# Where the delta rule enters the projection: five steps earlier in a table of orders

## The chip, the cores and the metric

The kernel runs on one core of a Trainium2 chip. The metric is the device time of one execution in microseconds (us). TensorE is called PE in the profile, VectorE DVE, ScalarE ACT, GpSimd POOL and SyncE SP; PEld are TensorE's weight loads.

## What is computed

Two layers of a streaming encoder, for 1024 prompt tokens and 8 x 16 sample tokens at once. Each layer norms its input, modulates it by a vector that a small matrix product makes from a condition (adaLN), and projects it with one combined matrix. Three mixers then share the columns; a second half with a gated convolution and two large products closes the layer and is not touched here.

```python
h = rms_norm(x, norm1_g) * (1 + scale1) + shift1
u = h @ w_in
gdn_out = gdn_mixer(...)      # convolution, then the gated delta rule in chunks of 64
att = dsa_prompt(...)         # indexer scores, the 256 best keys, softmax attention
ssm_out = ssd_mixer(...)      # convolution, then a state-space scan
x = x + gate1 * (concatenate([gdn_out, att, ssm_out]) @ w_out)
```

The delta rule of a chunk solves a triangular system of 64 rows (`triangular_solve` in `_gdn_chunk`), and carries a state from chunk to chunk. The 256 best keys of a query are found here by bisection on the bits of a threshold.

## The kernel before

Every engine's program is written out by hand, with semaphores between them; each engine works its instructions in the order in which they are written. Between the norm and the output product of a layer, the work is cut into lanes. A lane is a Python generator on each engine that has a part in it, and each `yield` ends a step. One list, `order`, says in which order the lanes take steps, and it is the same for PE, DVE, ACT and SP: `advance(lanes)` (line 500) walks through it and calls the lane's next step; a name for which an engine has no lane is passed over. POOL has a program of its own without lanes.

The lanes, with the letters of the table:

- **D**, the projection: 24 tiles of 128 output columns (`D_TILES`), nine steps each (`DH = 9`) and two closing steps, 218 in all. On PE (line 867) eight steps have two 128x512 float32 matmuls each, and the ninth, called the closing step here, eight 128x128 ones for the sample tokens. In the trace a float32 matmul shows as two instructions, so a plain step is 4 of them. ACT empties the accumulators (lines 1707 to 1731); of a convolution tile DVE does the taps (lines 2364 to 2385), ACT then a silu over 1152 columns (line 1571), and POOL stores the tile to `scr` in DRAM (line 3085). Tiles 4 to 9 of the list are q, k and v of the delta rule; tiles 10 and 11 are its output gate, which have a silu and no convolution.
- **I**, the indexer, 38 steps; **A**, a part of the modulation, 25 steps, in layer 0 alone (lines 801 and 810 on PE, 2059 on DVE).
- **B**, the bisection, 111 steps. A round is three steps: DVE makes candidates and counts four score tiles (line 2227), ACT counts three more with a sign pass each (line 1760), DVE settles the bit. After 32 rounds, 14 steps make the masks on DVE (lines 2311 to 2330).
- **G**, the delta rule, 124 steps: four pairs of 128-token tiles with 27 steps each, then the sample tile with 16. A pair has five steps of preparation (lines 997 to 1040 on PE: decay rows in the first; sums for the norms of q and k in the second, L1010, which needs ACT's squares, L1797, of the loaded q and k), ten steps that build the inverse in five doublings (lines 1049, 1056 and 1060; ACT copies between, line 1822; DVE updates, line 2051), and twelve chunk steps with the state (lines 1081 to 1100). SP loads q, k and v from `scr` (line 658) and the gates (line 662); the first load waits for the store of tile 9, and the gates for the stores of tiles 10 and 11.
- **T**, the softmax attention, 36 steps (lines 1283 to 1347 on PE); **S**, the state-space scan.

The steps of one stretch of the list are spread evenly by `weave`:

```python
D_A = 12 * DH
D_I = D_A - DH - I_HOPS
B_A = 40
G_D = 92
order = weave(D=DH) + weave(D=I_HOPS, I=I_HOPS) + weave(D=D_I, A=A_HOPS, B=B_A) + \
    weave(D=D_HOPS - D_A, G=G_D, B=B_HOPS - B_A) + weave(G=G_HOPS - G_D, T=T_HOPS) + weave(S=S_HOPS)
```

So the third stretch has 61 steps of D with 25 of A and 40 of B; the fourth 110 of D with 92 of G and 71 of B; the fifth 32 of G with 36 of T.

Of the kernel before, what the change touches and what calls it, by code (L numbers as in the profile page):

```python
# [46 lines left out]
ND, DH = len(D_TILES), 9  # L47
# [25 lines left out]
def weave(**counts):  # L73

    total = sum(counts.values())
    made, out = dict.fromkeys(counts, 0), []
    for i in range(total):
        name = max(counts, key=lambda k: counts[k] * (i + 1) - made[k] * total)
        made[name] += 1
        out.append(name)  # L80
    return out
# [86 lines left out]
def build(nc, a):  # L168
# [3 lines left out]
    with ctx:  # L172
# [308 lines left out]
        def down_w(d):  # L481
# [8 lines left out]
        A_HOPS = 3 * ADA_P + 1  # L490
        B_HOPS = 3 * 32 + 1 + 14
        D_HOPS = ND * DH + D_TAIL
        D_A = 12 * DH
        D_I = D_A - DH - I_HOPS
        B_A = 40
        G_D = 92
        order = weave(D=DH) + weave(D=I_HOPS, I=I_HOPS) + weave(D=D_I, A=A_HOPS, B=B_A) + \
            weave(D=D_HOPS - D_A, G=G_D, B=B_HOPS - B_A) + weave(G=G_HOPS - G_D, T=T_HOPS) + weave(S=S_HOPS)

# [2748 lines left out]
```

How the kernel before makes its waits and increments, by code:

```python
        @block.sync  # L559
# [12 lines left out]
                def load_w(n, src, width=1024):  # L572
                    r = l * R_ALL + n
                    if r == 0:
                        sp.wait_ge(*ada_rows.at(0, 1))
                    if r >= 4:
                        sp.wait_ge(*ring_freed(r - 4))
                    sp.dma_start(ring[:, r % 4, 0:width], src).then_inc(*w_loaded[r % 4].up())
# [7 lines left out]
                def load_ada(i):  # L586
                    if i >= 2:
                        sp.wait_ge(*ada_rows.at(0, 4 + i - 1))
                    for j in range(4):
                        sp.dma_start(ada_w[i % 2][j], a["w_ada"][0, (4 + i) * 4 + j]).then_inc(*ada_loaded[i % 2].up())
# [1 line left out]
                def load_ada_next(i):  # L592
                    sp.wait_ge(*ada_rows.at(0, 4 + ADA_P + i))
                    for j in range(4):
                        sp.dma_start(ada_f[j], a["w_ada"][1, i * 4 + j]).then_inc(*ada_next_in.up())
                def load_kidx(c):
                    for r in range(2):
                        src = a["kidx"][l].rearrange("p (b r) s -> p b r s", r=2)
                        sp.dma_start(kbuf[HALF[r]], src[HALF[r], :, r, c * 512:(c + 1) * 512]).then_inc(*kidx_in.up())
                if l == 1:
                    sp.wait_ge(*ff_used.at(l - 1, 8 * NF))
                    sp.dma_start(par[:, :], a["par"][l]).then_inc(*params_in.up())
                for n in range(4):
                    load_pos(n)
```

## Time and profile before

| | |
|---|---|
| median of three runs | 4184.43 us (4180.91 to 4187.42) |
| profiled execution | 4182.27 us, span 4179.8 us |
| PE, DVE, ACT busy in the span | 3958.8, 2237.8, 1082.9 us |
| layer 0: third, fourth, fifth stretch of the list, about | 261 to 391, 391 to 747, 747 to 950 us |
| layer 1: the same | 2340 to 2452, 2452 to 2808, 2808 to 3012 us |

Times of the trace count from the start of the span. A row of the timeline is one instruction or several equal ones that follow each other. A bracket at its end is the idle time of the engine before it and what ended it. PEclk is the granted clock of PE as a share of 2.4 GHz; it has two levels, 1.0 and 0.5, and a stretch shows their mean.

### The profile page before, as it was taken

Reading aid. Unit: us, or ns where it says so; the run is one execution under the profiler, and the core shown is the slowest. Engines: PE = TensorE matmul, PEld = TensorE weight load, DVE = VectorE, ACT = ScalarE, POOL = GpSimd, SP = SyncE. Lnnn points to the kernel's source line nnn. Section 1 sums busy time; section 2 is a strip of 40 time slices with the busy share of each in tenths; the row PEclk is TensorE's granted clock in tenths of the full one; section 3 lists DMA queues with packets and bytes.
Section 4 is the critical chain, followed back from the end, with each engine's and each line's share of the span. In section 5 each row is a group of like instructions: output and inputs, shape, how many; then the busy total and the mean of one; then the engine's idle time right before and its main releaser. Section 6 shows DMA issues by size and latency. Waiting matters only on the chain.

```text
span 4179.8 us, 54686 instructions
## 1 busy us (share of the span) xinstructions
PE 3958.8 (95%) x21234; PEld 2221.1 (53%) x21264; DVE 2237.8 (54%) x4580; ACT 1082.9 (26%) x2250; POOL 66.7 (2%) x124
## 2 busy tenths in 40 slices
PE   6999998889999999999999999979899999999997
PEld 3545554567555555545555455546675555555553
DVE  3256667546355444554542576674463554445446
ACT  2246553334210000000022465524341100000001
POOL 0000000000000000000000000000000000000000
PEclk9999999999999999999999999989999999999998
DMA  6234111323322231120132121122323111101111
GB/s 226 75 129 141 46 57 44 114 90 126 106 76 91 95 118 61 41 86 31 42 119 82 50 78 50 59 80 106 112 74 121 36 41 41 41 31 67 60 36 61
DMA packets 128066, 327.94 MB, mean 78 GB/s; under 512 B 10816, under 2 KB 61696, under 8 KB 121280
## 3 DMA queue, kind: packets, MB, share of 16 engines
q1 hardware_dynamic: 107968, 268.79, 18.5%
q0 software_dynamic: 9792, 35.86, 2.2%
q10 hardware_dynamic: 10048, 19.80, 1.6%
q8 instruction: 168, 2.75, 0.3%
q14 instruction: 90, 0.74, 0.1%
HBM read 261.42 MB, written 54.47 MB: 76 GB/s over the span
## 4 chain that ended last, share of the span: by engine, by line
PE 80%; DVE 11%; DVEq 3%; ACT 2%; issue 2%; ACTq 1%; DMA 0%; SPq 0%
PE PS L1407 36%; PE PS L867 11%; PE PS L1151 5%; PE PS L1430 4%; DVE big L2048 3%; PE PS L852 2%; DVE big L2051 2%; DVE big L2227 2%; PE PS L976 2%; PE PS L1318 2%; PE PS L1500 1%; DVE hT L2051 1%; PE PS L801 1%; PE PS L1338 1%; PE PS L905 1%
## 5 line engine op out<-in xcount | busy, mean ns | idle before, releaser
L867 PE MATMUL PS<-hT,ring 128*128 128x512 f32 (+1 forms) x2304 | 831.9, 505 | 2.7 <-ACTq L1726 2.7
L867 PEld LDWEIGHTS PS<-hT,ring 128*128 128x128 f32 x2304 | 366.5, 193 | 319.2 <-issue 302.8
L1407 PE MATMUL PS<-hT,ring 128*128 128x512 f32 x832 | 367.5, 593 | 5.6 <-issue 5.6
L1407 PE MATMUL PS<-xT 128*128 128x512 f32 x704 | 309.9, 592 | 3.4 <-DVEq L2804 2.7
L1407 PE MATMUL PS<-hT,xT 128*128 128x512 f32 x704 | 310.8, 594 | 0.0
L1407 PEld LDWEIGHTS PS<-hT,ring 128*128 128x128 f32 x832 | 157.1, 190 | 205.1 <-issue 204.9
L1760 ACT ACTIVATE big<-xT,tk 128x896 bf16<-128x896 f32 (+2 forms) x192 | 231.7, 1207 | 55.4 <-DVEq L2244 43.7
L2227 DVE TENSOR_SCALAR_CACHE_REDUCE big<-xT,tk 128x384 bf16<-128x384 f32 (+5 forms) x262 | 215.1, 821 | 25.8 <-issue 0.5
L1151 PE MATMUL PS<-big,ring 128*128 128x512 f32 x512 | 227.0, 592 | 0.0
L1407 PEld LDWEIGHTS PS<-xT 128*128 128x128 f32 x704 | 133.5, 190 | 172.8 <-issue 167.7
L1571 ACT ACTIVATE big<-big 128x1152 f32<-128x1152 f32 x72 | 83.8, 1163 | 543.5 <-DVEq L2987 529.6
L1407 PEld LDWEIGHTS PS<-hT,xT 128*128 128x128 f32 x704 | 130.4, 190 | 147.5 <-issue 147.5
L2051 DVE TENSOR_TENSOR xT<-xT,PS 128x512 f32<-128x512 f32 x132 | 86.8, 685 | 214.0 <-PE PS L1407 208.6
L2051 DVE TENSOR_TENSOR big<-big 128x2 f32<-128x2 f32 (+6 forms) x227 | 132.9, 586 | 91.8 <-ACTq L1672 28.5
L1407 PE MATMUL PS<-big,ring 128*128 128x512 f32 x400 | 175.9, 592 | 0.0
L1430 PEld LDWEIGHTS PS<-hT,ring 128*128 128x128 f32 x1408 | 164.1, 192 | 21.0 <-issue 21.0
L2051 DVE TENSOR_TENSOR big<-big,PS 128x512 f32<-128x512 f32 (+2 forms) x200 | 107.0, 558 | 119.2 <-PE PS L1060 89.4
L1430 PE MATMUL PS<-hT,ring 128*128 128x128 f32 x1408 | 164.3, 275 | 0.0
L1983 ACT ACTIVATE fext<-PS 128x128 f32<-128x128 f32 x44 | 12.3, 279 | 580.6 <-PE PS L1430 580.6
L1407 PE MATMUL PS<-xT,ring 128*128 128x512 f32 x352 | 158.2, 592 | 0.0
L2051 DVE TENSOR_TENSOR hT<-hT,PS 128x512 f32<-128x512 f32 x148 | 101.3, 685 | 105.7 <-PE PS L1407 99.6
L1407 PE MATMUL PS<-big,hT 128*128 128x512 f32 x352 | 156.3, 592 | 0.0
(393 smaller groups left out, 5307.5 us busy)
## 6 DMA issues: line engine op xcount, KB each, us to landing
big<-in_w_ada SPq DMA_DIRECT2D x80, 512.0 KB, 6.1
ring<-in_w_in SPq DMA_DIRECT2D x54, 512.0 KB, 3.6
scr<-big POOLq DMA_DIRECT2D x40, 576.0 KB, 3.1
ring<-in_w_gate SPq DMA_DIRECT2D x44, 512.0 KB, 3.6
ring<-in_w_up SPq DMA_DIRECT2D x44, 512.0 KB, 4.5
ring<-in_w_out SPq DMA_DIRECT2D x32, 512.0 KB, 3.5
hT<-in_kcache SPq DMA_DIRECT2D x16, 1024.0 KB, 6.5
hT<-in_vcache SPq DMA_DIRECT2D x16, 1024.0 KB, 7.0
```

The source lines that it names most:

```text
L852: i = mm(pset(n % 2)[:, c0:c0 + m], w[:, k, :], hT[:, k, c0:c0 + m], start=(k == 0), stop=(k == KT - 1))
L867: x = mm(PS[:, o:o + m], w[:, k, :], hT[:, k, c0:c0 + m], start=(k == 0), stop=(k == KT - 1))
L976: i = mm(bank(6 + t % 2, VW), hT[:, k, t * 128:(t + 1) * 128], wv[:, k, :], start=(k == 0), stop=(k == KT - 1))
L1151: i = mm(bank(3 if early else 2 * c + n % 2), w[:, k, :], mixT[:, k, 512 * c:512 * c + 512], start=(k == 0), stop=(k == KT - 1))
L1318: n = mm(PS[:, z:z + 128], prob[u % 2][:, x:x + 128], diag[u % 2][:, c, h, :], start=True, stop=True)
L1407: i = mm(bank(b), w[:, k, :], x[:, k, :], start=(k == 0), stop=(k == n - 1))
L1430: i = mm(PS[:, o:o + 128], w[:, k, :], hT[:, k, TPR:TOK], start=(k == 0), stop=(k == KT - 1))
L1571: return act_(dst, src, ACT.Silu)
L1760: act_(act_any[:, 0:SC_N[j]], scores[:, SC_OFF[j]:SC_OFF[j] + SC_N[j]], ACT.Sign, scale=SCALE[:, j:j + 1], bias=BIAS[:, j:j + 1], accum_ou ...
L2048: return V.scalar_tensor_tensor(out=out, in0=in0, scalar=scalar, in1=in1, op0=op0, op1=op1)
L2051: return V.tensor_tensor(out, in0, in1, op)
L2227: V.tensor_scalar(sel_any[:, 0:SC_N[j]], scores[:, SC_OFF[j]:SC_OFF[j] + SC_N[j]], cand[:, j:j + 1].bitcast(f32), 0.0, ALU.is_ge, ALU.add, ...
```

## The change

`D_A` goes from 108 to 103, `G_D` from 92 to 96.

```diff
-        D_A = 12 * DH
+        D_A = 11 * DH + 4
...
-        G_D = 92
+        G_D = 96
```

The third stretch has now 56 steps of D with the same 25 of A and 40 of B; the fourth 115 of D with 96 of G (0.835 to a step of D, before 0.836) and the same 71 of B (0.617, before 0.645); the fifth 28 of G with the same 36 of T. The list is the same for both layers.

PE, layer 0, where the third stretch ends and the fourth begins (`ring` holds the projection's weights, `silc` is the condition; L801 and L810 are lane A, L867 is D, L997 to L1010 are G). Before:

```order
L801 MATMUL PS<-big,silc 9x128 x16
L867 MATMUL PS<-hT,ring 128x512 x6
L810 MATMUL PS<-cf,big 128x36
L867 MATMUL PS<-hT,ring 128x512 x4
L867 MATMUL PS<-hT,ring 128x128 x8
L867 MATMUL PS<-hT,ring 128x512 x2
L997 MATMUL PS<-stk,cb 128x512
L1000 MATMUL PS<-cf,ga 64x64 x16
L867 MATMUL PS<-hT,ring 128x512 x2
L1010 MATMUL PS<-big,cf 128x512 x2
```

Now:

```order
L801 MATMUL PS<-big,silc 9x128 x16
L867 MATMUL PS<-hT,ring 128x512 x2
L867 MATMUL PS<-hT,ring 128x128 x8
L867 MATMUL PS<-hT,ring 128x512 x2
L810 MATMUL PS<-cf,big 128x36
L867 MATMUL PS<-hT,ring 128x512 x8
L997 MATMUL PS<-stk,cb 128x512
L1000 MATMUL PS<-cf,ga 64x64 x16
L867 MATMUL PS<-hT,ring 128x512 x2
L1010 MATMUL PS<-big,cf 128x512 x2
```

The closing step of tile 11 stood two rows ahead of L997; the closing step that is now four rows ahead is that of tile 10, and tile 11 is in its middle when the delta rule begins.

ACT at the same place (L1760 are sign passes of the bisection, L1571 on `PS` are evacuations of tiles 10 and 11, L1797 the squares, L1566 the table for the exponential). Before:

```order
L1760 ACTIVATE big,tk<-xT,tk 128x1040
L1571 ACTIVATE big<-PS 128x512
L1571 ACTIVATE big<-PS 128x128
L1797 ACTIVATE big<-xT 128x512 x2
L1566 ACT_TABLE_LOAD
```

Now:

```order
L1760 ACTIVATE big,tk<-xT,tk 128x1040
L1571 ACTIVATE big<-PS 128x512
L1797 ACTIVATE big<-xT 128x512 x2
L1566 ACT_TABLE_LOAD
```

As many sign passes stand ahead of the squares as before; two evacuations of tile 11 have moved behind them, with a load of silu's table.

PE where the projection ends and the attention begins (L1297 and L1301 are the first logits, L1318 and L1338 the next steps of T, L1049 to L1060 doublings of the fourth pair, L1081 its first chunk step). Before:

```order
L867 MATMUL PS<-hT,ring 128x128 x8
L1049 MATMUL PS<-big 64x64 x16
L1056 MATMUL PS<-big 64x64 x16
L1060 MATMUL PS<-big 64x64 x16
L1297 MATMUL PS<-big 128x128 x2
L1301 MATMUL PS<-cb 128x128 x2
L1049 MATMUL PS<-big 64x64 x16
L1297 MATMUL PS<-big 128x128 x2
L1301 MATMUL PS<-cb 128x128 x2
L1318 MATMUL PS<-big 128x128 x2
```

Now:

```order
L867 MATMUL PS<-hT,ring 128x512 x2
L1049 MATMUL PS<-big 64x64 x16
L867 MATMUL PS<-hT,ring 128x512 x2
L1056 MATMUL PS<-big 64x64 x16
L1060 MATMUL PS<-big 64x64 x16
L867 MATMUL PS<-hT,ring 128x128 x8
L1049 MATMUL PS<-big 64x64 x16
L1060 MATMUL PS<-big 64x64 x16
L1297 MATMUL PS<-big 128x128 x2
L1301 MATMUL PS<-cb 128x128 x2
L1081 MATMUL PS<-xT 64x64 x8
```

The fourth and fifth doubling of the fourth pair stood behind the first logits; they now stand among the last steps of the projection, and a chunk step stands behind the first logits.

SP has one weight load more ahead of the first load of q, k and v, and the gate loads (line 662) directly behind it, ahead of a weight load that stood between.

## Rows read from the trace of the kernel before

**Rows 1.** The page's head and its first part: busy time, share, instructions.

```profile
span 4179.8 us, 54686 instructions
...
PE 3958.8 (95%) x21234; PEld 2221.1 (53%) x21264; DVE 2237.8 (54%) x4580; ACT 1082.9 (26%) x2250; POOL 66.7 (2%) x124
```

**Rows 2.** Busy time by stretch; the last three numbers are PEclk, DMA share, GB/s.

```profile
core 0: us, PE busy (x) PEld busy (x) DVE busy (x) ACT busy (x) POOL busy (x), PEclk, DMA share, GB/s
261.00:391.00 130.00, 129.89 (x866) 68.29 (x865) 99.40 (x305) 77.62 (x123) 3.73 (x7) 1.00 0.50 180
391.00:660.00 269.00, 255.81 (x2537) 149.72 (x2536) 170.76 (x447) 151.50 (x285) 5.32 (x10) 0.99 0.17 55
660.00:747.00 87.00, 64.98 (x597) 39.80 (x597) 72.26 (x145) 27.95 (x64) 2.13 (x4) 0.87 0.20 70
747.00:771.00 24.00, 16.70 (x218) 13.54 (x214) 12.60 (x33) 5.69 (x21) 0.00 (x0) 0.70 0.24 95
...
2340.00:2452.00 112.00, 109.27 (x337) 54.82 (x336) 86.97 (x257) 76.37 (x119) 3.73 (x7) 1.00 0.22 76
```

**Rows 3.** Waits of DVE, 2340 to 2452: us in total, times, longest.

```profile
DVE tk L2051 <- ACTq L1766: 9.5, 7, 3.5
```

**Rows 4.** Waits of DVE, 391 to 660.

```profile
DVE big L2051 <- PE PS L1060: 28.4, 11, 4.0
...
DVE xT L2048 <- PE PS L1100: 8.6, 8, 1.9
DVE big L2048 <- PE PS L1081: 6.9, 5, 2.5
```

**Rows 5.** Timeline of PE, layer 0 (380 to 396) and layer 1 (2425 to 2460).

```profile
395.27 1.02 PE L1010 MATMUL PS<-big,cf 128*128 128x512 f32 x2
...
2426.81 26.42 PE L867 MATMUL PS<-hT,ring 128*128 128x512 f32 x84 [1.10 <-ACTq L1726]
...
2456.28 1.88 PE L1010 MATMUL PS<-big,cf 128*128 128x512 f32 x4
```

**Rows 6.** Timeline of ACT, layer 0 (384 to 396) and layer 1 (2449 to 2456).

```profile
385.86 1.25 ACT L1760 ACTIVATE big<-xT,tk 128x1040 bf16<-128x1040 f32 x1
...
390.94 1.15 ACT L1797 ACTIVATE big<-xT 128x512 f32<-128x512 f32 x2
...
2450.64 1.25 ACT L1760 ACTIVATE big<-xT,tk 128x1040 bf16<-128x1040 f32 x1
...
2452.96 1.15 ACT L1797 ACTIVATE big<-xT 128x512 f32<-128x512 f32 x2
```

**Rows 7.** Timeline of POOL and of SP's queue, layer 1: issues of DMAs.

```profile
2436.76 0.53 POOL L3085 DMA_DIRECT2D scr<-big  x1 [15.60 <-ACT big L1571]
...
2440.86 0.96 SPq L658 DMA_DIRECT2D xT<-scr  x2
```

**Rows 8.** DMA issues of the whole span: KB each, median us to landing.

```profile
xT<-scr SPq DMA_DIRECT2D x18, 384.0 KB, 4.4
```

**Rows 9.** Waits of PE, 660 to 747.

```profile
PE PS L1088 <- DVE big L2048: 10.1, 2, 9.2
```

**Rows 10.** Busy time by stretch, around that wait.

```profile
660.00:680.00 20.00, 10.80 (x58) 6.37 (x57) 16.54 (x54) 5.81 (x19) 0.00 (x0) 0.74 0.09 28
```

**Rows 11.** Groups of PE's instructions, 391 to 747: busy us, mean ns.

```profile
L867 PE MATMUL PS<-hT,ring 128*128 128x512 f32 (+1 forms) x575 | 214.0, 511 | 0.0
```

**Rows 12.** Timeline of PE, 740 to 772.

```profile
741.09 1.98 PE L1049 MATMUL PS<-big 64*64 64x64 f32 x32 [3.27 <-DVEq L2480]
...
751.64 1.97 PE L1049 MATMUL PS<-big 64*64 64x64 f32 x32 [3.36 <-DVEq L2480]
755.65 0.80 PE L1297 MATMUL PS<-big 64*128 64x128 f32 x4 [2.04 <-ACTq L1919]
...
757.67 1.97 PE L1056 MATMUL PS<-big 64*64 64x64 f32 x32
759.43 1.92 PE L1060 MATMUL PS<-big 64*64 64x64 f32 x32
...
764.19 0.71 PE L1318 MATMUL PS<-fext,big 128*128 128x128 f32 x4 [1.90 <-DVE fext L2699]
...
765.42 1.97 PE L1049 MATMUL PS<-big 64*64 64x64 f32 x32
...
769.96 1.15 PE L1060 MATMUL PS<-big 64*64 64x64 f32 x32
```

**Rows 13.** Timeline of DVE, 742 to 752.

```profile
742.60 0.75 DVE L2314 TENSOR_SCALAR big<-xT,tk 128x1040 bf16<-128x1040 f32 x1
743.42 2.32 DVE L2316 TENSOR_TENSOR_SCAN big<-one_t,big 128x1040 f32<-128x1040 f32 x1
...
749.27 0.23 DVE L2330 TENSOR_SCALAR xT<-big 128x128 bf16<-128x128 f32 x1
```

## The prediction

> **What bounds the kernel now.** I read the page first, then the busy time by stretch, then the waits of the engines in these stretches, and last the timeline where the moved steps begin and end. TensorE is busy 95% of the span [rows 1], so a change of order can gain or lose only in the few stretches where it is not: these are the ones that the table of orders sets. Layer 0 shows them, layer 1 repeats them [rows 2].
>
> In the stretch of projection with the sample modulation and the first bisection rounds (261 to 391, layer 1: 2340 to 2452) TensorE is full, 129.89 of 130.00 us. But VectorE works 86.97 of 112.00 us in layer 1 and waits 9.5 us more for ScalarE [rows 2, 3]; nearly all that is left are gaps too short for the list of waits. So VectorE and ScalarE, which hand a bisection round back and forth, are there almost as late as TensorE. In the stretch of projection with delta rule and bisection (391 to 660) TensorE is busy 255.81 of 269.00 us and VectorE waits for it: 28.4 us for the doubling of the inverse alone [rows 2, 4]. In its last part (660 to 747), where the bisection ends and the masks are made, it is the other way round: VectorE works 72.26 of 87.00 us, TensorE 64.98, at a granted clock of 0.87 [rows 2]. Then comes the delta rule with the softmax attention; its first 24 us have the clock at 0.70 and TensorE busy 16.70 [rows 2].
>
> The profiled execution took 4182.27 us, 2.2 below the median of the three runs; all sums below are against 4182.27. About 0.2%, 8.4 us, is what a measurement of this kernel can tell from no change.
>
> **The change part by part.** No instruction is added or dropped; four terms, each for two layers.
>
> *The start.* The second delta step, the first that needs loaded data (L1010), stood behind twelve tiles and two steps of projection, and now stands five projection steps earlier, one of them a closing one. Fifteen steps, two of them closing, take 26.42 us [rows 5], so a step is 1.76 us and five are 8.8. That is the most the start can gain. What stands against it: the squares (L1797) that this step waits for are behind all the sign passes of forty bisection steps on ScalarE, before and after; of ScalarE's work only two evacuations move behind them. In layer 0 the last pass ends near 387.1 [rows 6]; with 1.15 us of squares the second delta step can begin at about 388.3 instead of 395.27 [rows 5, 6], 7.0 us earlier. In layer 1 the last pass ends near 2451.9 [rows 6], squares at 2453.1, and the step began at 2456.28 [rows 5]: 3.2 us earlier. The bounds are 0 (rounds that stand closer together end later) and 8.8 (the passes lose the 9.5 us of waits). I take 7 and 4, nearest to the rows: 11 us gained. For the rest of the 8.8 TensorE now waits, 4.8 us in layer 1.
>
> *The loads.* The first load of q, k and v (L658) is no longer ahead of one weight load, and the gate loads (L662), which wait for the store of tile 11, now stand ahead of the weights of the tile four further on. In layer 1 the last store is issued at 2436.76, the load at 2440.86, and such a load lands 4.4 us later [rows 7, 8], about 2446: six us ahead of ScalarE. The weights delayed are first used three tiles later, over 60 us. I cost both at nothing; if the cover were gone (squares at 2446), it would be the load that sets the same start.
>
> *The clock.* After a wait of 9.2 us on L1088 the granted clock of the 20 us around it was 0.74 [rows 9, 10], that is some 10 us at 1.2 instead of 2.4 GHz. A wait of 4.8 us is half of that: 5 us at the lower level, 2 us lost, once, with 0 and 5 as its ends.
>
> *The stretch.* It gets five projection steps, 8.8 us of TensorE, and four delta steps. Its matmuls outside the projection are 255.81 + 64.98 [rows 2] less 214.0 [rows 11] = 106.8 us for 92 delta steps, 1.16 each, so 4.6: together 13.4 us a layer. At the share of the full part (255.81 of 269.00) this takes 14.1 us. The bisection stays at 71 steps, so its last 14 steps now span 22.7 projection steps instead of 21.7; the 2.7 us of work of one step and 0.8 of a delta step fall where TensorE idles 22 of 87 us, and cost what VectorE needs for them, about 1.2 us by its share of the stretch. So 14.1 - 2.8 + 1.2 = 12.5 us a layer, 25 in all. Ends: 10.7 a layer if that work is free, and 20 if all five steps run at the pace of the mask part, 87 us over 21.7 steps, 4.0 each.
>
> *The head of the attention.* The last two doublings of the inverse in the fourth pair leave it. There their matmuls took about 9.0 us at the lower clock (1.97, 1.97 and 1.92 overlapping, 1.97, 1.15), and TensorE waited 3.36 us for the first [rows 12]. So 12.4 us a layer at most; 4.6 at the least, their work at full clock. The attention's own waits there (2.04 and 1.90 us, [rows 12]) stay, since softmax of one step must end before the next logits, and a chunk step of the delta rule that now stands beside it covers less. I take 8 a layer, between the two, 16 in all.
>
> Sum: -11 + 2 + 25 - 16 = 0, so 4182 us: no change. All lower ends together give -21, all upper ones about +29; they will not come together.
>
> A rule against this reading: busy time by matmul is a poor sign of how near TensorE is to its limit, and the share of weight loads is a better one (the Trainium skill, Perfetto Trace Analysis, Identifying the Most-Contended Engine). By it, with weight loads at 149.72 of 269.00 us [rows 2], the five steps might fit into the stretch. The trace speaks against it here, since VectorE waits for TensorE there [rows 4]; it stands below as a rival.
>
> **The rivals.**
> *The waits move with the doublings (slower).* In the mask part VectorE works one mask block of some 7 us without a break, from 742.60 to 749.50, ahead of the update that the next doubling waits for [rows 13], and TensorE waited 3.27 and 3.36 us on both sides of it [rows 12]. Two doublings per layer now stand there with only one projection step, 1.76 us, between their steps. If the block is longer than that cover, the wait of 3.3 us a layer is added, and the head gives back only the 4.6 us of work: 2 x (3.3 + 3.4) = 13.4 us, 4196. For it: those rows. Against: the steps left in the head now start behind finished doublings. It decides from a wait above 1.8 us before L1049 of the fourth and fifth doubling.
> *The head keeps its clock (faster).* If the doublings take their wait and the lower clock along, the head gives 12.4 us a layer, 8.8 more: 4173. If the passes also end sooner, so that layer 1's start gains its whole 8.8 and no clock is lost, 4167. For it: the head is where the clock is lowest [rows 2]. Against: the attention's own waits.
> *Projection steps are free in the stretch.* By that rule, the projection part of the 25 us (2 x 8.8 / 0.95 = 18.5, less the 2 us already taken off) goes: 4166. Against it: [rows 4].
> *The start does not move at all*, because the first loads land late: it takes a store or load 6 us slower than in [rows 7, 8]; the 11 us are then lost, 4193.
>
> **How the numbers follow.** Forecast 0.55, with a range of its own of 8 us to either side from the halves of the bounds. Waits that move 0.21, head at its clock 0.17, free steps 0.05, late loads 0.02. The range reaches from 4167 to 4196, which takes in the two larger rivals and leaves about 2 in 10 out. Faster by over 0.2% needs under 4173.9: most of the second rival and the third, 0.20. Slower needs over 4190.6: the first rival, the last, and a tail, 0.23. Within it 0.57.
>
> **What would show it.** Right: the second delta step of layer 0 begins about 7 us earlier and that of layer 1 about 4, with a new TensorE wait of 3 to 6 us before L1010 in layer 1 and almost none in layer 0; the projection ends some 5 us later in layer 0 and 10 in layer 1, by 12.5 less the start; the time from the first L1297 of the head to the end of the delta rule falls by about 8. Wrong: no wait before L1010 in layer 1 (the chain was not behind ScalarE); a stretch longer by over 17 us a layer; a head shorter by under 6 or over 11.

## The result and the profile after

The changed kernel takes 4204.66 us, median of 5 runs (4199.6 to 4210.12), beside 4180.91 to 4188.71 in four runs of the kernel before in the same sitting (a fifth took 8195.78 us and is left out): a ratio of 1.0047, 95% interval 1.0035 to 1.006, so about 20 us slower. The forecast was 4182, its range ended at 4196. The same kernel a second time gave 1.0046 (1.0034 to 1.0058). Its profiled execution below is the slowest of its five, 5.5 us over the median; the second one, used beside it, has a span of 4195.0.

The head of the page of the changed kernel, beside [rows 1]:

```profile
span 4207.7 us, 54716 instructions
...
PE 3979.7 (95%) x21264; PEld 2222.2 (53%) x21264; DVE 2240.2 (53%) x4580; ACT 1082.3 (26%) x2250; POOL 66.7 (2%) x124
```

TensorE is busy 20.9 us longer with the same instructions. Most of it is work at the lower clock; some 6 us are 30 matmuls that the profile of the kernel before does not show (x21234 there, x21264 here). To see where the time goes, both traces are cut at the same events: first projection step, second delta step (first L1010), first logits of the head (first L1297), end of the delta rule (last L1141). Busy time by stretch between them, layer 0 and then layer 1, first of the kernel before (the seventh number is the granted clock):

```profile
133.70:395.30 261.60, 261.49 (x1345) 126.32 (x1344) 143.59 (x377) 117.51 (x216) 5.82 (x10) 0.99 0.39 130
395.30:747.40 352.10, 316.89 (x3098) 187.61 (x3096) 243.34 (x593) 175.35 (x339) 6.92 (x13) 0.96 0.17 57
747.40:948.90 201.50, 176.32 (x1728) 121.45 (x1741) 95.94 (x310) 75.20 (x211) 0.54 (x1) 0.93 0.25 89
2212.40:2456.30 243.90, 241.17 (x817) 112.90 (x816) 132.48 (x335) 116.56 (x213) 5.82 (x10) 0.99 0.25 79
2456.30:2808.10 351.80, 315.91 (x3096) 186.32 (x3094) 243.02 (x592) 176.29 (x343) 6.93 (x13) 0.96 0.17 57
2808.10:3010.60 202.50, 176.81 (x1728) 121.64 (x1741) 96.45 (x311) 75.29 (x211) 0.54 (x1) 0.93 0.25 89
```

and of the changed kernel:

```profile
130.90:387.70 256.80, 254.50 (x1313) 121.98 (x1312) 143.74 (x377) 116.65 (x214) 5.28 (x9) 0.98 0.39 128
387.70:756.00 368.30, 333.13 (x3290) 196.59 (x3288) 243.91 (x597) 177.07 (x344) 7.45 (x14) 0.96 0.15 50
756.00:955.10 199.10, 174.38 (x1581) 115.47 (x1581) 96.06 (x306) 74.28 (x210) 0.54 (x1) 0.91 0.29 103
2223.30:2465.00 241.70, 234.55 (x785) 108.87 (x783) 132.53 (x335) 113.66 (x206) 5.30 (x9) 0.98 0.24 75
2465.00:2837.80 372.80, 336.42 (x3288) 198.24 (x3289) 243.85 (x597) 179.56 (x351) 7.47 (x14) 0.95 0.15 50
2837.80:3037.20 199.40, 174.82 (x1584) 115.67 (x1581) 96.16 (x306) 74.37 (x210) 0.54 (x1) 0.91 0.29 103
```

The start gains 4.8 and 2.2 us, the stretch loses 16.2 and 21.0, the head gains 2.4 and 3.1. That makes 24.7 of the 27.9 us between the two spans.

A length has three parts. Waits are the gaps between TensorE's matmuls. Matmul time inside the pieces that the profile grants at half of full speed (1.2 of 2.4 GHz) counts at half. What is left is work at full clock. Worked out so from the trace, both layers together, in us:

| part | kernel | length | waits | matmuls at 1.2 GHz | work at full clock |
|---|---|---|---|---|---|
| start | before | 505.5 | 2.8 | 13.6 | 495.8 |
| | changed | 498.5 | 9.4 | 20.4 | 478.9 |
| | changed, second profile | 498.5 | 9.4 | 20.4 | 478.9 |
| stretch | before | 703.9 | 71.1 | 37.9 | 614.0 |
| | changed | 741.1 | 71.6 | 52.1 | 643.5 |
| | changed, second profile | 737.9 | 66.3 | 56.8 | 643.2 |
| head | before | 404.1 | 50.9 | 50.7 | 327.9 |
| | changed | 398.5 | 49.1 | 54.2 | 322.2 |
| | changed, second profile | 394.1 | 55.0 | 43.5 | 317.4 |

In the two heads the profile of the kernel before lacks 30 matmuls and the second profile of the changed kernel 28 (lines 1283 and 1295); the first profile has them all, and so has that of e14 below, a kernel in the old order. What is missing counts as a wait here: by the work of the profiles that have them (333.6 us in e14's heads, 322.2), 5.7 us of the 50.9 before and 4.8 us of the 55.0 are no waits.

With this put right the last column only moves between the parts: 16.9 us leave the start and 11.4 the head, 29.2 to 29.5 come to the stretch, which cancels to about 1 us. A changed order can win or lose only in the middle columns. Waits grew by 11 us in the first profile and by 7 in the second, and matmul time at 1.2 GHz by 24.5 and 18.5, which costs half of that.

Three places show how. **The start of layer 1**, timeline of TensorE:

```profile
2458.82 1.98 PE L867 MATMUL PS<-hT,ring 128*128 128x512 f32 x4 [1.00 <-ACT big L1571]
...
2464.99 1.98 PE L1010 MATMUL PS<-big,cf 128*128 128x512 f32 x4 [0.98 <-ACT big L1797]
2466.81 1.88 PE L867 MATMUL PS<-hT,ring 128*128 128x512 f32 x4
2471.72 0.62 PE L1016 MATMUL PS<-cf,xT 128*128 128x128 f32 x2 [3.04 <-DVEq L2436]
```

and of ScalarE:

```profile
2451.51 1.16 ACT L1571 ACTIVATE big<-big 128x1152 f32<-128x1152 f32 x1 [3.00 <-DVEq L2379]
2454.02 1.13 ACT L1760 ACTIVATE big<-xT,tk 128x896 bf16<-128x896 f32 x1 [1.34 <-DVEq L2244]
...
2462.96 0.19 ACT L1760 ACTIVATION_READ_ACCUMULATOR big<-xT,tk 128x1 f32 x1
2463.30 0.60 ACT L1571 ACTIVATE big<-PS 128x512 f32<-128x512 f32 x1 [0.15 <-issue]
2463.79 1.14 ACT L1797 ACTIVATE big<-xT 128x512 f32<-128x512 f32 x2
```

The last sign pass, with the read of its sum, ends 239.9 us after the first projection step, and the squares follow behind one evacuation. In the kernel before it ended after 239.6 us, 2451.98 less 2212.4:

```profile
2451.80 0.18 ACT L1760 ACTIVATION_READ_ACCUMULATOR big<-xT,tk 128x1 f32 x1
```

TensorE, with five steps less, waits for that: already in the projection steps ahead, whose PSUM ScalarE empties late. Waits of TensorE there (2335 to 2467; us in total, times, longest):

```profile
PE PS L867 <- ACTq L1726: 5.2, 3, 2.5
PE PS L867 <- ACT big L1571: 1.0, 1, 1.0
PE PS L1010 <- ACT big L1797: 1.0, 1, 1.0
```

**A chunk step in the stretch**, layer 0, timeline of TensorE:

```profile
565.00 1.98 PE L867 MATMUL PS<-hT,ring 128*128 128x512 f32 x4
569.22 0.45 PE L1097 MATMUL PS<-big 64*64 64x64 f32 x8 [2.24 <-DVE big L2051]
```

and of VectorE in the same us:

```profile
562.53 0.85 DVE L2048 SCALAR_TENSOR_TENSOR big<-PS,ga,big 64x64 f32<-64x64 f32 x4 [0.24 <-PE PS L1081]
567.01 0.17 DVE L2051 TENSOR_TENSOR tk<-tk 128x7 int32<-128x7 f32 x1 [3.63 <-ACTq L1766]
...
568.05 0.61 DVE L2227 TENSOR_SCALAR_CACHE_REDUCE big<-xT,tk 128x384 bf16<-128x384 f32 x1
568.59 0.08 DVE L2227 DVE_READ_ACCUMULATOR big<-xT,tk 128x1 f32 x1
568.75 0.42 DVE L2051 TENSOR_TENSOR big<-PS,ga 64x256 f32<-64x256 f32 x1
```

VectorE works its instructions in the order in which they are written. Here a bisection round stands ahead of the delta rule's update: it waits 3.63 us for ScalarE's sign pass, then counts, and the update of the chunk comes at 568.75. TensorE waits 2.24 us. In the waits of TensorE the stretch of layer 0 (383 to 667) has 4.1 us of this kind:

```profile
PE PS L1097 <- DVE big L2051: 4.1, 3, 2.2
```

where the kernel before had 0.6 (391 to 660):

```profile
PE PS L1097 <- DVE big L2051: 0.6, 1, 0.6
```

**The head**, timeline of TensorE in layer 0, beside [rows 12]:

```profile
744.29 1.66 PE L1049 MATMUL PS<-big 64*64 64x64 f32 x32 [2.90 <-DVEq L2480]
...
752.98 1.15 PE L1049 MATMUL PS<-big 64*64 64x64 f32 x32
754.83 1.15 PE L1060 MATMUL PS<-big 64*64 64x64 f32 x32 [0.70 <-ACT big L1822]
755.91 0.49 PE L1297 MATMUL PS<-big 64*128 64x128 f32 x4
...
762.34 1.12 PE L1081 MATMUL PS<-xT 64*64 64x64 f32 x16 [5.72 <-DVEq L2483]
766.35 0.80 PE L1297 MATMUL PS<-big 64*128 64x128 f32 x4 [2.89 <-ACTq L1919]
```

and of VectorE, beside [rows 13]:

```profile
755.32 2.32 DVE L2316 TENSOR_TENSOR_SCAN big<-one_t,big 128x1040 f32<-128x1040 f32 x1
757.71 1.30 DVE L2048 SCALAR_TENSOR_TENSOR big<-big,tk 128x1040 f32<-128x1040 f32 x1
759.09 1.30 DVE L2048 SCALAR_TENSOR_TENSOR big<-xT,tk,big 128x1040 bf16<-128x1040 f32 x1
...
761.56 0.69 DVE L2051 TENSOR_TENSOR big<-big,PS 128x512 f32<-128x512 f32 x1 [0.17 <-issue]
```

The last mask block is again on VectorE when TensorE comes to the delta rule, now ahead of the last update of the inverse (761.56), on which the first chunk step (L1081) waits.

### The profile page after: what moved, and what is told of

It is laid out like the page before. It is cut to its first block, busy times and chain, and to the rows that moved or that the text cites. A ratio compares the mean times of both kernels' runs of the same rounds, so it can differ in the third digit from the quotient of the medians.

```text
span 4207.7 us, 54716 instructions
## 1 busy us (share of the span) xinstructions
PE 3979.7 (95%) x21264; PEld 2222.2 (53%) x21264; DVE 2240.2 (53%) x4580; ACT 1082.3 (26%) x2250; POOL 66.7 (2%) x124
## 4 chain that ended last, share of the span: by engine, by line
PE 81%; DVE 10%; DVEq 3%; ACT 3%; issue 2%; ACTq 1%; DMA 0%; SPq 0%
PE PS L1407 36%; PE PS L867 12%; PE PS L1151 5%; PE PS L1430 4%; PE PS L852 2%; DVE big L2048 2%; DVE big L2051 2%; PE PS L976 2%; DVE big L2227 2%; PE PS L1500 1%; PE PS L1318 1%; DVE hT L2051 1%; PE PS L801 1%; PE PS L1049 1%; PE PS L1333 1%
## 5 line engine op out<-in xcount | busy, mean ns | idle before, releaser
L867 PE MATMUL PS<-hT,ring 128*128 128x512 f32 (+1 forms) x2304 | 844.5, 510 | 6.2 <-ACTq L1726 5.2
L867 PEld LDWEIGHTS PS<-hT,ring 128*128 128x128 f32 x2304 | 369.1, 194 | 326.5 <-issue 310.9
L1760 ACT ACTIVATE big<-xT,tk 128x896 bf16<-128x896 f32 (+2 forms) x192 | 232.1, 1209 | 77.9 <-DVEq L2244 66.0
L1571 ACT ACTIVATE big<-big 128x1152 f32<-128x1152 f32 x72 | 83.8, 1164 | 540.6 <-DVEq L2987 529.7
```

Of the source, the lines that this page charges most:

```text
L867: x = mm(PS[:, o:o + m], w[:, k, :], hT[:, k, c0:c0 + m], start=(k == 0), stop=(k == KT - 1))
L1571: return act_(dst, src, ACT.Silu)
L1760: act_(act_any[:, 0:SC_N[j]], scores[:, SC_OFF[j]:SC_OFF[j] + SC_N[j]], ACT.Sign, scale=SCALE[:, j:j + 1], bias=BIAS[:, j:j + 1], accum_ou ...
```

## Experiments

Each ratio is against runs of the kernel before that were taken together with it; differences in us below are differences of ratios times 4185 or of medians. Lengths and the two middle columns are taken from one profile each, both layers together.

| kernel | ratio (95%) | start | stretch | head | waits | at 1.2 GHz |
|---|---|---|---|---|---|---|
| before | 1 | 505.5 | 703.9 | 404.1 | 124.8 | 102.2 |
| changed | 1.0047 (1.0035-1.006) | 498.5 | 741.1 | 398.5 | 130.1 | 126.7 |
| after_again | 1.0046 (1.0034-1.0058) | 498.5 | 737.9 | 394.1 | 130.7 | 120.7 |
| e1_start_only | 1.006 (1.0048-1.0072) | 498.5 | 742.3 | 406.6 | 138.0 | 144.6 |
| e2_doublings_only | 1.0036 (1.0025-1.0047) | 505.6 | 732.7 | 396.2 | 131.9 | 128.8 |
| e3_round_later | 1.0008 (0.9996-1.0019) | 493.7 | 736.5 | 391.7 | 136.5 | 92.4 |
| e17_before_round_later | 1.0023 (1.0014-1.0032) | 501.6 | 724.3 | 401.3 | 137.5 | 104.7 |
| e4_masks_sooner | 1.0025 (1.0016-1.0035) | 495.2 | 748.0 | 384.8 | 135.6 | 105.3 |
| e5_masks_sooner_old_place | 1.0009 (0.9998-1.0019) | 505.5 | 718.5 | 397.7 | 129.9 | 107.7 |
| e7_round_later_masks_sooner | 1.0065 (1.0048-1.0082) | 493.5 | 773.3 | 378.9 | 139.5 | 137.2 |
| e9_light_before | 0.9903 (0.9888-0.9919) | 501.6 | 671.7 | 404.9 | 91.8 | 99.5 |
| e10_light_after | 0.9908 (0.9892-0.9923) | 480.9 | 700.7 | 395.9 | 92.8 | 93.5 |
| e12_short_masks_before | 0.9937 (0.9924-0.9949) | 505.5 | 682.7 | 403.6 | 104.4 | 87.2 |
| e13_short_masks_after | 0.9978 (0.9969-0.9987) | 495.2 | 724.7 | 391.1 | 117.5 | 95.1 |
| e14_short_rounds_before | 0.9948 (0.9935-0.996) | 501.6 | 695.5 | 399.1 | 104.6 | 100.3 |
| e15_short_rounds_after | 0.9953 (0.9939-0.9967) | 484.2 | 715.6 | 395.6 | 94.8 | 116.2 |
| e6_waits_filled | 1.0043 (1.003-1.0055) | 498.5 | 732.5 | 397.3 | 116.7 | 95.1 |
| e11_waits_filled_ahead | 1.0033 (1.0022-1.0045) | 495.1 | 736.2 | 393.5 | 113.3 | 96.6 |
| e8_before_filled | 1.0004 (0.9995-1.0013) | 505.5 | 707.4 | 404.0 | 113.3 | 95.1 |
| e16_round_later_filled | 1.0024 (1.0013-1.0035) | 489.8 | 743.2 | 396.9 | 111.2 | 113.4 |

The profiles of the changed kernel and of e12 to e15 have all matmuls. In the others 28 or 30 are missing from the heads, and 5 to 6 us of their waits are these.

### The two halves of the change alone

```diff
 e1, against the changed kernel        e2, against the changed kernel
-        G_D = 96                      -        D_A = 11 * DH + 4
+        G_D = 92                      +        D_A = 12 * DH
```

> The five projection steps are moved, the four steps of the delta rule are not. Theory (the start is held by the bisection rounds of ScalarE and VectorE, so that most of the five steps is only carried into the stretch): start as in the changed kernel, about 5 us earlier in layer 0 and 2 in layer 1; stretch 9 to 12 us longer a layer; head as before, near 202 us from the first L1297 to the end of the delta rule. Together 4187 + 8 to 16 = 4195 to 4203. Rival (the loss of the changed kernel comes from the doublings alone): within 3 us of the kernel before, 4184 to 4190.

> The four delta rule steps (two doublings of the inverse) are moved into the stretch, the projection steps stay. Theory (the waits of the doublings are handed on: the first chunk step now waits behind the last mask block, and what follows runs at 1.2 GHz): stretch 5 to 8 us longer a layer, head only 2 to 4 us shorter, first L1081 of the head behind a wait of 5 to 6 us; 4187 + 4 to 10 = 4191 to 4197. Rival (the doublings gain in the head what they cost in the stretch, all loss is the start's): 4184 to 4189, head 7 to 9 us shorter.

Each half alone is slower: 25 us and 15 us (0.006 and 0.0036 of 4185), together they are 20. So they don't add, and neither is "the" cost. e1's start is that of the changed kernel to 0.1 us, as the theory has it, but its total lies above the theory's range: its stretch grew by 38.4 us where 18 to 24 were expected, with 44.7 us more at 1.2 GHz (82.6 of the table's 144.6 lie in it). Its waits stand at other delta steps than in the changed kernel, 8.5 us in one place, in its waits of TensorE (387 to 700):

```profile
PE PS L1081 <- DVE big L2051: 9.4, 2, 8.5
PE PS L1016 <- DVEq L2436: 4.8, 3, 2.2
PE PS L1040 <- DVEq L2456: 4.5, 2, 4.0
```

In e2 the stretch pays 14.4 us a layer for four delta steps, of it 5.7 work at full clock; the head gains 4. The theory's 5 to 8 for the stretch was too low. The wait of 5.7 us before the first L1081 is there in e2 too.

### The same kernel again

> The changed kernel once more, nothing altered, for a second profile of it. Theory (its loss is mostly TensorE's clock): TensorE spends again 25 us or more longer at 1.2 GHz than the 182.5 us of the kernel before, and its waits are 5 to 9 us longer in all; median 4200 to 4208. Rival (the low clock was chance in one profile): under 195 us at 1.2 GHz, and a median still of 4200 or more.

4201.15 us; 18.5 us more of matmuls at 1.2 GHz in the three parts than before. Taken with idle time, the profile has 206.5 us at 1.2 GHz in the whole span beside 182.5: 24 more, a little under the 25 expected, and far from the rival's 195. The low clock was not chance in one profile, though its size differs: the first had 220.3.

### Moving a round, moving the masks

```diff
 e3 and e17: one bisection round (three steps) behind the second delta step
-        B_A = 40
+        B_A = 37
 e4 and e5: bisection and masks end four projection steps sooner
-            weave(D=D_HOPS - D_A, G=G_D, B=B_HOPS - B_A) + ...
+            weave(D=D_HOPS - D_A - 4, G=G_D - 4, B=B_HOPS - B_A) + weave(D=4, G=4) + ...
```

e3 and e4 start from the changed kernel, e5 and e17 from the kernel before, e7 has both edits.

> As the changed kernel, but one bisection round (three steps) is taken from the stretch before the second delta step and put into the one after it. Theory (that step waits for the rounds): the second delta step of layer 1 comes about 5 us earlier than in the changed kernel, that of layer 0 about 1 us; the stretch takes the round in VectorE's gaps for 0 to 3 us a layer; 4205 - 6 + 0 to 6 = 4199 to 4205. Rival (the step waits for its loads): the start does not move in layer 1, 4205 to 4210.

> As the changed kernel, but the bisection and the masks end four projection steps sooner, so that the last mask block is not in front of the first chunk step. Theory (this block costs the head its gain, by a wait of 5.7 us and about 20 us at 1.2 GHz behind it): the wait before the first L1081 falls under 2 us, the time from the first L1297 to the end of the delta rule falls from 199 to 187 to 193 us, the stretch is 0 to 4 us longer; 4205 - 2 x (2 to 12) = 4181 to 4201, likeliest 4191. Rival (the head is held by the attention's own chain): head within 2 us of 199, 4203 to 4208.

> The kernel before (start and doublings at their old places), with the bisection and the masks ended four projection steps sooner. Theory (a mask block of VectorE ahead of a delta rule step costs a wait of 3 to 6 us and a stretch of lower clock behind it, wherever it stands): the waits of 3.3 and 3.4 us before the last two doublings go, head 3 to 8 us shorter, stretch 0 to 4 longer, 4185 - 2 x (0 to 7) = 4171 to 4185, likeliest 4178. Rival (masks pushed together cost VectorE as much in the stretch): 4184 to 4192.

> The changed kernel, with both one bisection round put behind the second delta step and the masks ended four projection steps sooner. Theory (the two act at different places, the start and the head): both gains add, 4205 - 16 - 8 = 4181, 4175 to 4186, level with the kernel before or below it. Rival (both take away the same low clock, or the rounds moved later meet the masks moved sooner): 4187 to 4197.

> The kernel before with one bisection round put behind the second delta step. Theory (a round there helps only where the start is held by the rounds, which at the old place it is not): start 0 to 3 us earlier in layer 1, the round costs 0 to 5 us a layer in the stretch, 4182 to 4192. Rival (fewer rounds beside the first tiles help in any order, or the round meets the delta steps better where it now stands): 4168 to 4179.

One round later takes 16 us off the changed kernel, more than the theory's range allows, and puts 10 on the kernel before. Only 4.8 of the 16 are the start's (2.5 in layer 0, 2.3 in layer 1, where 5 were expected); in its profile the rest is clock: 28 us less of matmuls at 1.2 GHz than in the second profile of the changed kernel, worth 14, against 6 us more of waits. In e17 the start is 3.9 us shorter, but the stretch 20.4 longer, 12.5 of it in waits; the median, 4191.72, lies at the upper end of the theory's range, with 10 us a layer in the stretch where 0 to 5 were expected. The same round in the same place is a gain beside one order and a loss beside the other.

The masks four steps sooner do nearly what was expected in the head: the wait before L1081 goes and the head falls to 194.5 and 190.3 us a layer. But the stretch takes 10.1 us back over both layers (second profile), and the total is 9 us less than the changed kernel's, at the far end of the theory. At the old place (e5) they bring no gain: 1.0009, the rival's result. Both edits together should have given 4181 and gave 4210, with e1 the slowest of all, and the longest stretch. Why these two clash was not followed up.

### Short passes: all, masks only, rounds only

```diff
 rounds (VectorE, L2227; ScalarE, L1760): 64 columns, thresholds set for 64
-                    V.tensor_scalar(sel_any[:, 0:SC_N[j]], scores[:, SC_OFF[j]:SC_OFF[j] + SC_N[j]],
+                    V.tensor_scalar(sel_any[:, 0:64], scores[:, SC_OFF[j]:SC_OFF[j] + 64],
...
-                                act_(act_any[:, 0:SC_N[j]], scores[:, SC_OFF[j]:SC_OFF[j] + SC_N[j]], ACT.Sign,
+                                act_(act_any[:, 0:64], scores[:, SC_OFF[j]:SC_OFF[j] + 64], ACT.Sign,
 masks (L2311 to L2322): 64 columns, the last pass (L2325) whole
-                        n = SC_N[j]
+                        n = 64
```

> The kernel before, in which every counting pass of the bisection and every pass of the masks but the last covers 64 columns instead of 384 to 1040, on VectorE and ScalarE (the thresholds are then others, and so are the outputs; the order, the instructions and their waits stay). Theory (what the order costs lies in where VectorE's long passes stand between the delta rule's steps): waits and low clock of both stretches fall, 4183 - 15 to 45 = 4138 to 4168. Rival (TensorE's own work and the transfers set the time): 4175 to 4183.

> The changed kernel with the same short passes. Theory: with VectorE's and ScalarE's long passes gone, the start is held by nothing and the moved steps meet no passes, so that the two orders come within 6 us of each other, either way, where 20 lay between them. Rival (the five projection and four delta steps cost what they cost wherever VectorE is): still 14 to 22 us above the short-pass kernel in the old order.

> The kernel before with only the passes of the masks shortened to 64 columns (the masks and so the outputs are others); the bisection rounds are whole. Both theories: the wait of 9.2 us and the waits of the mask part shrink, 4183 - 10 to 30 = 4153 to 4173.

> The changed kernel with the same short masks. Theory A (most of the 20 us come from the bisection rounds, which hold the start and stand between the delta steps): still 10 to 16 us above the short-mask kernel in the old order. Theory B (they come from the mask part and the last mask block): within 6 us of it.

> The kernel before with only the counting passes of the bisection rounds shortened to 64 columns, on VectorE and ScalarE (other thresholds, so other outputs); the masks are whole. Both theories: 4183 - 5 to 25 = 4158 to 4178, the start of layer 1 unheld.

> The changed kernel with the same short rounds. Theory A: within 8 us of the short-round kernel in the old order, and the second delta step comes 8 to 9 us earlier in both layers. Theory B: still 12 to 20 us above it.

This shows whose work it is. The instructions of TensorE and the two orders are unchanged, only passes on VectorE and ScalarE are shorter. With all short the two orders are 3.4 us apart (4141.92 and 4145.29), with short rounds 3.3 (4160.75 and 4164.06; by the ratios 0.0005 of 4185, 2 us), neither clear of noise. With short masks alone 17 us stay (0.9978 less 0.9937), even a little more than theory A's 10 to 16. So the loss goes with the bisection rounds, as theory A has it, and the masks, which I had looked at, are hardly part of it. With short masks the head does gain 12.5 us, but the stretch then loses 42.1.

Two things are not shown. The rounds' passes were shortened on both engines at once, so it is open which of the two matters. And the cuts are not alike: short rounds take 142 us off VectorE's busy time in the three parts and 147 off ScalarE's (e15 beside the second profile of the changed kernel), short masks 55 off VectorE's alone (e13).

With short rounds the start of the new order gains its whole five steps. Busy time by stretch of e15, start and stretch of layer 0:

```profile
131.90:384.50 252.60, 252.60 (x1313) 121.24 (x1312) 115.62 (x377) 86.70 (x213) 5.29 (x9) 0.99 0.39 130
384.50:742.20 357.70, 334.34 (x3290) 197.18 (x3288) 200.62 (x597) 133.28 (x345) 7.46 (x14) 0.96 0.16 52
```

TensorE is busy all 252.60 us of the start; in the same order with whole rounds it was 254.50 of 256.80. The start is 17.4 us shorter than e14's over both layers: 8.7 a layer, the 8.8 that five steps are worth. In the stretch the added work covers waits (45.6 us instead of 58.9), where with whole rounds it covered none or 5 us (71.6 and 66.3 instead of 71.1). It is the waits that the rounds change: over the three parts they fall by 9.8 us from e14 to e15, where they grew by 7 to 11. The lower clock does not go with the rounds, as far as one profile each can tell: matmul time at 1.2 GHz still grows by 15.9 us, worth 8, which the waits pay for. The waits of VectorE show that it is no longer late: those for TensorE's doublings (383 to 667) grow from the changed kernel's

```profile
DVE big L2051 <- PE PS L1060: 33.2, 11, 4.0
```

to e15's

```profile
DVE big L2051 <- PE PS L1060: 45.8, 13, 5.1
```

### Filling the waits

```diff
+                def keep_warm(n):
+                    for x in range(n):
+                        mm(PS[:, 3584:3968], ident_b, m3(stk[:, 1, :], 6), start=True, stop=True)
...
+                                if (q, p, c) == (2, 1, 1):
+                                    keep_warm(40)
                                 pe.wait_ge(*g["r"].at(l, ch))
```

> The changed kernel, with added matmuls whose output nobody reads, in the two longest waits of a layer: 40 of 128x384 ahead of the 9.1 us wait on the last chunk step of the third pair, 25 ahead of the 5.7 us wait on the first chunk step of the head. Theory (most of the loss is the clock, which falls behind waits): after these two places at least half of the 10 and the 20 us at 1.2 GHz go, 5 to 12 us a layer, 4205 - 10 to 24 = 4181 to 4195. Rival (the waits themselves are the loss and the clock follows the thin work around them): the time at 1.2 GHz falls by under 8 us a layer, 4198 to 4208.

> The changed kernel with unread matmuls of 128x384, 40 ahead of the wait on the last chunk step of the third pair (as in e6_waits_filled) and 30 ahead of the wait for the finished inverse of the fourth pair, which in e6_waits_filled they followed. Theory (the low clock behind the 5.7 us wait costs the head some 4 us a layer): 2.7 us a layer from the first place, 2 to 5 from the second, 4203 - 9 to 15 = 4188 to 4194. Rival (the clock falls elsewhere instead): 4196 to 4204.

> The kernel before with unread matmuls of 128x384, 40 ahead of its 9.2 us wait on the third chunk step of the third pair and 15 ahead of its 3.4 us wait on the fourth doubling of the fourth pair. Theory (clock behind waits): 2.7 us a layer as in e6_waits_filled and 0 to 3 more, 4183 - 5 to 11 = 4172 to 4178. Rival (the added work is late in places and costs what the clock gives back): 4180 to 4186.

> The changed kernel with one bisection round put behind the second delta step (as in e3_round_later) and the unread matmuls of e11_waits_filled_ahead. If the two gains (16 and 8 us) add: 4185 - 5 = 4177 to 4183, below the kernel before; if the round that was moved already took the low clock away: 4184 to 4190.

The added matmuls (40 take 6.66 us) do keep the clock. Behind the 9.1 us wait the changed kernel has 0.74:

```profile
681.00:692.00 11.00, 10.95 (x70) 5.84 (x70) 9.41 (x22) 1.15 (x2) 0.00 (x0) 0.74 0.01 1
```

and e6, in the same 11 us of work, 1.00:

```profile
681.60:692.60 11.00, 10.95 (x75) 5.78 (x76) 10.12 (x23) 2.89 (x10) 0.00 (x0) 1.00 0.01 1
```

But this is worth 2.7 us a layer in the stretch (364.0 and 368.5 us beside 366.7 and 371.2 of the second profile), not the 5 to 12 that I expected of the two places; of the 10.2 us at the lower clock, which began at 676.4 us, 4.6 lay in the wait itself, where they cost nothing. At the second place e6's matmuls came behind the wait, since it is the wait for the finished inverse that TensorE stands at, and cost time; e11 has them ahead of it. It ended between its theory and its rival, 5 to 6 us under the changed kernel (1.0033, with intervals that overlap). The fill gains nothing in the kernel before (e8, 1.0004), nor on top of the later round (e16, 4190.66, where 4184 to 4190 stood for the case that the round had already taken the low clock away; its ratio of 1.0024 is above e3's 1.0008). No version with whole passes was faster than the kernel before.

## Why the prediction was wrong

| both layers, us | forecast | measured | second profile |
|---|---|---|---|
| start, with its clock | -11 + 2 | -7.0 | -7.0 |
| stretch | +25 | +37.2 | +34.0 |
| head | -16 | -5.6 | -10.0 |

Two steps failed: the stretch, 9 to 12 us too cheap, above all by a lower clock that was put at nothing there, and the head, credited with 6 to 10 us too much, for waits and a lower clock that did not go.

**What bounds the kernel.** Right that only the stretches with waits can gain or lose. TensorE's work at full clock, as the profiles show it, is 3891.5 us in the whole span before and 3891.2 in the second profile of the changed kernel. The prediction then added up terms of work and of waits together, so that the part that cannot change the sum (work) hid how small and uncertain the part was that can.

**The start** (11 us with 2 back for the clock): 7.0 measured, 4.8 and 2.2. In layer 1 the mechanism was as told, the last sign pass and the squares behind it at the forecast time, but TensorE waited 6.2 us in the projection steps ahead (2.7 before the change) and only 0.98 before L1010, not 4.8. So the sign of being wrong, no wait before L1010, was nearly met, though the chain named did set the start: it held the evacuations first. In layer 0 it was another: TensorE was delayed not by the squares but by the sample modulation, in the same denser stretch,

```profile
331.48 0.48 PE L810 MATMUL PS<-cf,big 128*128 128x36 f32 x2 [2.30 <-DVEq L2060]
```

and by 3.4 us more at 1.2 GHz behind this wait; the rest, 8.6 us of work, did go. A miss of 2 us, in layer 0 not for the reason given.

**The clock** (+2 once): the low clock behind the new waits of the start cost 3.4 us over both layers (6.8 us of matmuls), but the stretch had 14.2 to 18.9 us more of them, 7 to 9 us, which no term had.

**The stretch** (12.5 a layer): 16.2 and 21.0, second profile 14.6 and 19.4. Its work was 14.7 a layer instead of 13.4. The four delta steps took 5.7 us in e2 and not 4.6: the two doublings are five groups of matmuls, and one group takes 1.15 us at full clock and 1.97 at the lower one [rows 12]. The five projection steps took 8.0 in e1 and not 8.8, so 1 us of the 14.7 has no owner. The larger error, 7 to 9 us over both layers, is the clock, which the prediction put at nothing here without a reason. Waits were to fall by 1.8 (26.8 of work less 25), as steps would fall where TensorE idles; they rose by 0.5 us in the first profile and fell by 4.8 in the second. How little that is shows with short rounds, where they fall by 13.3 (e15 beside e14). The prediction took "The bisection stays at 71 steps" as if that were neutral. It isn't: its rounds occupy VectorE in order, and wait there for ScalarE. Shifted by five projection steps, they meet other delta steps, and for the waits that the work covers others come, as the 4.1 us at L1097. With short rounds the two orders differ by 2 to 3 us, which is what the prediction said of the whole.

**The head** (-8 a layer): 2.4 and 3.1 (second profile 3.0 and 7.0), in three of the four under the 6 that was named as the sign of error. Work at full clock did leave it, 5.7 us a layer and so more than the 4.6 counted. What failed is the rest, the waits and the lower clock that were to go with the doublings, 6.8 us over both layers. Waits grew by 4 to 5 us instead: the wait of 3.36 us that I let go came back as 5.72 on the first chunk step and 2.89 in place of 2.04 on the next logits. The lower clock cost 1.8 us more in the first profile and 3.6 less in the second.

**The range.** The upper ends of the four terms (0, 5, 40 and -9.2) add to 36 and not to about 29, so the prediction's own terms reached to 4218; its range ended at 4196.

**The rivals.** "The waits move with the doublings" had the place and the reason (the mask block stands ahead of the next update) and came nearest in time, 4196; its own mark, a wait over 1.8 us before the fourth and fifth doubling, was met at the fourth (2.90) and not at the fifth, where the wait had gone to the chunk step. It is right for the head, but e13 says that it isn't the main cause: without long masks 17 us remain. "The head keeps its clock" fell: 0.91 in both layers beside 0.93 (second profile 0.92 and 0.94). "Projection steps are free" fell: the five steps cost 8 us of work at full clock a layer in e1, and the stretch grew by 14.5 a layer with the delta steps even where no long pass stood in the way (e10 against e9). The Trainium skill (Perfetto Trace Analysis, Identifying the Most-Contended Engine) names the share of weight loads as one of the better signs of how near TensorE is to its limit. By that share, 53% of the span, room was left; the trace does not agree, as the 8 us a layer show. "Late loads" did not occur.

**What stays open.** That the loss goes with the rounds is shown; which round beside which delta step costs how much is not. One round later is worth -16 us beside one order and +10 beside the other, and adding the earlier masks to it costs 24 (1.0065 beside 1.0008), and I have no rule that would have told this from the trace of before. The clock's part of it is read from one profile a kernel.

## What to carry to other kernels

When only the order changes, leave the work out of the sum: cut the trace at the same events and forecast only waits and time at the lower clock. An order of one engine is also an order of the in-order engines beside it, so for each moved step ask which long pass or which wait of another lane will now stand ahead of the result that it needs; "same density" does not keep that. To find out whose work it is, shorten one lane's passes in both orders and look at whether the difference goes; that told more here than moving things about.

## What was not expected of the hardware

The lower clock cost only where there was work: of the piece of 10.2 us at 1.2 GHz around the end of the 9.1 us wait, 4.6 us were wait, and filling that wait gave back 2.7 us. Its pieces also vary with the same order: the start of layer 1 took 241.7 us in both profiles of the changed kernel and 238.4 in e4 and e13, with the same order there and waits of 7.1 to 7.2 us in each, but 10.2 us of matmuls at 1.2 GHz in the one and 3.4 in the other. Some kernels spread widely, 4176.45 to 4206.27 over 12 runs of e3, beside 4177.89 to 4192.66 over 28 of the kernel before. It is not the sum of the waits that does it: e17 waits as long as e3 (137.5 and 136.5 us) and stays within 4189.41 to 4195.09 over 11 runs.
